# Expert stage of a two-layer model: a second place for the first matrices, and another place for the gathered rows

### What is the reference?

```python
def hierarchical_moe(h, w_group, b_group, w_expert, b_expert, w1, w3, w2):
    ...
    gates = p_grp * top_p / jnp.sum(top_p, axis=-1, keepdims=True)
    flat_e = (grp[:, None] * MOE_PER_GROUP + top_i).reshape(-1)
    ...
    def expert_block(args):
        xb, e = args
        return (jax.nn.silu(xb @ w1[e]) * (xb @ w3[e])) @ w2[e]

    ybuf = lax.map(expert_block, (xbuf.reshape(n_blocks, MOE_BLOCK, Dm), blk_e)).reshape(n_rows, Dm)
    y = ybuf[dest] * sg[:, None].astype(h.dtype)
    return jax.ops.segment_sum(y, stok, num_segments=n_tok).reshape(Bsz, L, Dm)
```

### Which lines change?

An added tile `odd_ring` holds the pair of first matrices of odd turns, with semaphores of its own; `ring[:, u, 0]` holds those of even turns. The pair for turn 1 is issued at the start of the expert stage, ahead of the store of the normalized rows. After that, the pair for turn i + 1 is issued when turn i - 1 has used its own, ahead of the second and third matrices of turn i, which are issued as before. The loops of the sync engine and of TensorE take two turns in a pass, to tell odd and even. `more_got` goes: the gathered rows of tiles 0 to 3 land in the even place of the first matrices, those of tile 4 in `first_got`.

```diff
--- before.py
+++ after.py
@@ -1396,12 +1396,14 @@
         names = ("cleared", "folded", "turned", "taken", "tail_turned", "tail_taken", "logits_made", "squared")
         self.s = {n: ph.sem(f"front_{n}") for n in names}
 
-    def load_weights(self, sp, expert, u, j):
+    def load_weights(self, sp, expert, u, j, ring=None, loaded=None):
 
         src = self.core.dram[("moe_w1", "moe_w3", "moe_w2")[j]][self.layer][bass.ds(expert, 1)]
         src = src.rearrange("a (p s) n -> (a p) (s n)", p=P) if j < 2 else src.rearrange("a (j p) n -> (a p) j n", p=P)
-        dst = self.ring[:, u, j] if j < 2 else self.ring[:, u, j].rearrange("p (j n) -> p j n", j=FF_TILES)
-        sp.dma_start(dst, src).then_inc(self.loaded[u][j], 16)
+        dst = self.ring[:, u, j] if ring is None else ring
+        if j == 2:
+            dst = dst.rearrange("p (j n) -> p j n", j=FF_TILES)
+        sp.dma_start(dst, src).then_inc(self.loaded[u][j] if loaded is None else loaded, 16)
 
     def load(self, sp):
         dram = self.core.dram
@@ -1522,6 +1524,8 @@
         hidden = ph.sb("hidden", [2 * CAP, D_FF])
         hidden_t = ph.sb("hidden_t", [P, FF_TILES, 2 * CAP])
         y_rows = ph.sb("y_rows", [2 * CAP, D])
+        odd_ring = ph.sb("odd_ring", [P, 2, FF_TILES * D])
+        odd_loaded = [ph.sem(f"odd_w0_loaded{u}") for u in range(2)]
         ps_x, ps_up, ps_y, ps_more = ([ph.ps(f"{n}{u}", [P, 512]) for u in range(2)]
                                       for n in ("ps_x", "ps_up", "ps_y", "ps_more"))
         ps_1, ps_3 = ps_up
@@ -1534,8 +1538,8 @@
         inside, row_sums, round_gates = (ph.sb(n, [P, 2, N_TILES]) for n in ("inside", "row_sums", "round_gates"))
         rows = ph.sb("rows", [P, 2, N_TILES], U32)
         first_got = front.by_token[:].rearrange("p t k n -> p (t k n)")[:, 0:4 * D].rearrange("p (g c n) -> p g c n", g=2, c=2)
-        more_got = ph.sb("more_got", [P, N_TILES - 2, 2, D])
-        got = [first_got[:, t] if t < 2 else more_got[:, t - 2] for t in range(N_TILES)]
+        got = [ring[:, t // 2, 0, 2 * D * (t % 2):2 * D * (t % 2 + 1)].rearrange("p (c n) -> p c n", c=2) for t in range(4)]
+        got.append(first_got[:, 0])
         late_gates, late_part = ph.sb("late_gates", [P, N_TILES, 2]), ph.sb("late_part", [P, N_TILES, 2])
         late_pick = ph.sb("late_pick", [P, N_TILES, 2, CAP])
         late_t = ph.sb("late_t", [2 * CAP, N_TOK])
@@ -1567,20 +1571,41 @@
         with ph.block() as block:
             @block.sync
             def _(sp):
+                def load_first(i, odd):
+                    for u in range(2):
+                        if odd:
+                            front.load_weights(sp, 2 * i + u, u, 0, odd_ring[:, u], odd_loaded[u])
+                        else:
+                            front.load_weights(sp, 2 * i + u, u, 0)
+
+                load_first(1, 1)
                 sp.wait_ge(s["scaled"], 1 + N_TILES)
                 sp.dma_start(core.hn_rows[0:full * P].rearrange("(t p) n -> p t n", p=P),
                              front.by_token[:, 0:full].rearrange("p t k n -> p t (k n)")).then_inc(rows_stored[0], 16)
                 sp.dma_start(core.hn_rows[full * P:], front.by_token[0:TAIL, full].rearrange("p k n -> p (k n)"))\
                   .then_inc(rows_stored[1], 16)
                 with sp.Fori(0, n_rounds(sp)) as r:
-                    with sp.Fori(0, TURNS) as i:
-                        n = TURNS * r + i
-
-                        with sp.If(n > 0):
-                            for u, j in LOAD_ORDER:
-                                sp.wait_ge(used[j], 1 + n)
-                                sp.nop(nofuse=True)
+                    def load_rest(i):
+                        for j in (1, 2):
+                            sp.wait_ge(used[j], 1 + TURNS * r + i)
+                            sp.nop(nofuse=True)
+                            for u in range(2):
                                 front.load_weights(sp, 2 * i + u, u, j)
+
+                    with sp.If(r > 0):
+                        sp.wait_ge(s["mixed"], 1 + N_TILES * r)
+                        sp.wait_ge(used[0], 1 + TURNS * r)
+                        sp.nop(nofuse=True)
+                        load_first(0, 0)
+                        load_first(1, 1)
+                        load_rest(0)
+                    with sp.Fori(0, TURNS // 2 - 1) as q:
+                        for i, odd in ((2 * q + 1, 0), (2 * q + 2, 1)):
+                            sp.wait_ge(used[0], 1 + TURNS * r + i)
+                            sp.nop(nofuse=True)
+                            load_first(i + 1, odd)
+                            load_rest(i)
+                    load_rest(TURNS - 1)
 
             @block.vector
             def _(dve):
@@ -1886,17 +1911,21 @@
                                                        x_rows[:, P * k:P * (k + 1)], core.ident[0:2 * CAP, 0:2 * CAP])
                         last.then_inc(s["x_turned"], 1)
 
-                    def up(j, n):
+                    def up(j, n, q=None, odd=0):
 
                         for u in range(2):
-                            pe.wait_ge(loaded[u][j], 1 + 16 * n)
+                            if j == 0:
+                                pe.wait_ge(odd_loaded[u] if odd else loaded[u][0], 1 + 16 * (TURNS // 2 * r + q + 1))
+                            else:
+                                pe.wait_ge(loaded[u][j], 1 + 16 * n)
 
                         pe.wait_ge(s["hidden_made"] if j else s["hidden_taken"], 1 + n - 1)
                         pe.nop(nofuse=True)
                         for k in range(SLOTS):
                             for u in range(2):
                                 mine = slice(CAP * u, CAP * (u + 1))
-                                last = nc.tensor.matmul(ps_up[j][mine, :], x[:, k, mine], ring[:, u, j, 512 * k:512 * (k + 1)],
+                                weights = odd_ring[:, u] if odd and j == 0 else ring[:, u, j]
+                                last = nc.tensor.matmul(ps_up[j][mine, :], x[:, k, mine], weights[:, 512 * k:512 * (k + 1)],
                                                         start=(k == 0), stop=(k == SLOTS - 1))
                         last.then_inc(used[j], 1)
 
@@ -1934,11 +1963,11 @@
 
                     sum_index(TURNS * r + 1)
                     turn_x(TURNS * r + 1)
-                    with pe.Fori(0, early) as i:
+                    def early_turn(i, q, odd):
                         n = TURNS * r + i + 1
                         pe.wait_ge(s["x_taken"], 1 + TURNS * r + i + 1)
                         pe.nop(nofuse=True)
-                        up(0, n)
+                        up(0, n, q, odd)
                         sum_index(TURNS * r + i + 2)
                         up(1, n)
                         turn_x(TURNS * r + i + 2)
@@ -1946,10 +1975,15 @@
                         pe.wait_ge(s["y_taken"], 1 + early * r + i)
                         pe.nop(nofuse=True)
                         down(n, range(2)).then_inc(used[2], 1)
+
+                    with pe.Fori(0, TURNS // 2 - 1) as q:
+                        early_turn(2 * q, q, 0)
+                        early_turn(2 * q + 1, q, 1)
+                    early_turn(TURNS - 2, TURNS // 2 - 1, 0)
                     n = TURNS * r + TURNS
                     pe.wait_ge(s["x_taken"], 1 + TURNS * r + TURNS)
                     pe.nop(nofuse=True)
-                    up(0, n)
+                    up(0, n, TURNS // 2 - 1, 1)
                     pe.wait_ge(s["late_picked"], 1 + r + 1)
                     pe.wait_ge(s["index_made"], 1 + TURNS * r + TURNS)
                     pe.nop(nofuse=True)
```

### What did one profiled run look like?

One profiled execution on the slowest core, in us unless ns is written; L12 is line 12 of the kernel. 1 busy time (PEld: TensorE's weight loads), 2 busy tenths in 40 slices (PEclk: granted clock), 3 DMA queues, 4 the chain that ended last, 5 costly groups with the idle time before them and its releaser, 6 DMA issues. The chain is left out here.

```text
span 2335.5 us, 40038 instructions
## 1 busy us (share of the span) xinstructions
PE 1863.9 (80%) x16276; PEld 1179.1 (50%) x16276; DVE 813.7 (35%) x1666; ACT 428.1 (18%) x982; POOL 186.9 (8%) x248
## 2 busy tenths in 40 slices
PE   3938999769999894887888886578967878878865
PEld 3716777449999672333333334457853333333323
DVE  5906888364444203111111113783022111111114
ACT  1103444542222112000000001332120000000001
POOL 0200000134333000000000002000000000000010
PEclk7968999759999897899989998898987999899987
DMA  2273443100000153999999994583525999999991
GB/s 102 77 188 147 141 141 113 30 9 4 4 4 4 62 235 115 376 423 423 422 421 421 423 423 176 203 288 111 188 89 193 425 421 422 420 423 424 421 418 54
DMA packets 121948, 548.20 MB, mean 235 GB/s; under 512 B 10960, under 2 KB 33488, under 8 KB 104784
## 3 DMA queue, kind: packets, MB, share of 16 engines
q1 hardware_dynamic: 107712, 495.07, 53.6%
q10 hardware_dynamic: 7056, 25.69, 2.9%
q0 software_dynamic: 7040, 25.43, 2.8%
HBM read 493.90 MB, written 51.48 MB: 234 GB/s over the span
## 5 line engine op out<-in xcount | busy, mean ns | idle before, releaser
L1899 PE MATMUL exp_ps_up<-moe_ring,exp_x 128*64 128x512 f32 x2048 | 508.7, 654 | 110.7 <-issue 106.9
L1899 PEld LDWEIGHTS exp_ps_up<-moe_ring,exp_x 128*64 128x64 f32 x2048 | 178.8, 150 | 413.0 <-issue 412.9
L1909 PE MATMUL exp_ps_y<-moe_ring,exp_hidden_t 128*64 128x512 f32 x1024 | 246.0, 635 | 64.1 <-DMA moe_ring<-in_moe_w 50.5
L1823 ACT ACT_TABLE_LOAD x30 | 38.5, 1283 | 899.5 <-PE exp_ps_up L1899 899.5
L1909 PEld LDWEIGHTS exp_ps_y<-moe_ring,exp_hidden_t 128*64 128x64 f32 x1024 | 87.9, 146 | 200.6 <-issue 200.3
L1740 DVE TENSOR_TENSOR exp_hidden<-exp_ps_up,exp_hidden 128x512 f32<-128x512 f32 x32 | 22.1, 692 | 331.5 <-PE exp_ps_up L1899 331.5
L1788 POOL DMA_INDIRECT exp_x_rows<-token_rows,exp_index x32 | 30.4, 948 | 1158.8 <-DVE exp_index L1673 1158.8
L2784 PE MATMUL glu_acc<-hn,glu_ring 128*128 128x264 f32 x512 | 117.9, 392 | 4.0 <-PEq L83 4.0
L1755 DVE COPY exp_y_rows<-exp_ps_y 128x512 f32<-128x512 f32 x60 | 38.7, 687 | 226.4 <-PE exp_ps_y L1909 226.4
L2784 PEld LDWEIGHTS glu_acc<-hn,glu_ring 128*128 128x128 f32 x512 | 98.5, 194 | 21.2 <-issue 4.1
L439 PE MATMUL att_acc<-hn,att_ring 128*128 128x272 f32 (+1 forms) x448 | 105.6, 389 | 0.0
(11 more groups left out here) (449 smaller groups left out, 2857.2 us busy)
## 6 DMA issues: line engine op xcount, KB each, us to landing
moe_ring<-in_moe_w SPq DMA_DIRECT2D x192, 2048.0 KB, 20.0
expert_rows<-exp_y_rows ACTq DMA_DIRECT2D x30, 512.0 KB, 10.2
s_f_rows<-att_f SPq DMA_DIRECT2D x32, 256.0 KB, 2.1
s_g_rows<-att_g_t SPq DMA_DIRECT2D x32, 256.0 KB, 2.1
s_g_t<-s_g_rows SPq DMA_DIRECT2D x16, 512.0 KB, 7.0
s_f<-s_f_rows SPq DMA_DIRECT2D x16, 512.0 KB, 7.1
glu_ring<-in_w_glu SPq DMA_DIRECT2D x16, 512.0 KB, 4.4
att_ring<-in_w_rw ACTq DMA_DIRECT2D x14, 512.0 KB, 3.7
```

Of the source, the lines that this page charges most:

```text
L1823: nc.scalar.activation(hidden[:, :], ps_1[0:2 * CAP, :], ACT.Silu).then_inc(s["silued"], 1)
L1899: last = nc.tensor.matmul(ps_up[j][mine, :], x[:, k, mine], ring[:, u, j, 512 * k:512 * (k + 1)], start=(k == 0), stop=(k == SLOTS - 1))
L1909: last = nc.tensor.matmul(ps_y[h][mine, :], hidden_t[:, f, mine], ring[:, u, 2, at:at + 512], start=(f == 0), stop=(f == FF_TILES - 1))
```

### How long did it take before?

| | before |
|---|---|
| median of three runs | 2339.1 us (2335.88 to 2340.35) |
| the profiled execution's own time | 2337.31 us |
| its span | 2335.5 us |
| granted TensorE clock, mean | 0.894 |
| PE busy | 1863.9 us (80%) |
| VectorE (DVE) busy | 813.7 us (35%) |
| ScalarE (ACT) busy | 428.1 us (18%) |
| bytes moved, mean rate | 548.20 MB, 235 GB/s |
| weights of the experts | 192 transfers of 2048 KB, 20.0 us from issue to landing (median) |
| store of a turn's result | 30 transfers of 512 KB, 10.2 us to landing |
| store of the normalized rows | 2 transfers of 2048 KB, 6.6 us to landing |

### Faster or slower?

Change in run time: -0.76%.

| | before | after |
|---|---|---|
| median | 2339.72 us (2335.88 to 2341.68, 4 runs) | 2321.09 us (2320.23 to 2323.67, 4 runs) |
| ratio to before | | 0.9924 (95% interval 0.9907 to 0.9941) |
| span of the profiled execution | 2335.5 us | 2318.5 us |
| granted TensorE clock, mean | 0.894 | 0.882 |

The kernel became 18.6 us faster; 26 were forecast. The page of the kernel after: its head, the DMA rate by slice, and from the groups the products with first and second matrices, which now stand in two groups: those with the added place (odd first matrices) and all the others (columns: line, engine, operation, output and input, count, then busy time and mean ns of one, then the idle time before them).

The account below looks back on a forecast made before the run. Weight transfers were taken to set the pace, DMA engines full at 422 GB/s. A gain of 14 us less 1 us of gather delay gave net 13 us in each of two layers, 26 us: 2313 us, between 2306 and 2322.

Parts of the forecast that it names:

- 14 us a layer: End of the expert stage: last turn's second and third pairs come 10 us sooner, gathers stop sharing engines; gain 14 us.
- a steady turn does not change: Middle turns: first matrices travel one turn further ahead, but bytes before every second and third matrix stay; turns not shortened.
- the early load delays the first gather by 1 us: Start of the expert stage: early load stands ahead of the normalized rows' store, delaying the gather by 1 us.
- the store's landing some 5 us later, near 905 us: Normalized rows' store, issued at 893.59 behind the early load, may land some 5 us later, near 905.
- the engines as full in all sixteen turns: Sixteen turns of an expert stage: weight transfers set the pace, DMA engines full at 422 GB/s, one pair about 10 us.
- turn 14's last matrices arrive when they did before: Near the stage's end: bytes ahead of second and third matrices stay the same, so turn 14's last arrive as now.

Follow-up runs that it names:

- the kernel with the step ahead in the middle: Kernel after, nothing loaded during routing, old load order up to turn 6, pairs of turns 7 and 8 issued together, then the new order: 2332.68 us, ratio 0.9973.

### Why the forecast of 26 us was right in direction and too high

**Main cause.** The second place lets the last turn's first pair travel a turn earlier. Between turn 14's third matrices and turn 15's, two pairs are left to load instead of three, and the gathers of the result rows no longer compete with the last pair as long. From turn 14's third product to the first matmul that spreads turn 15's result to the tokens, the kernel before took 53.6 and 56.2 us in its two layers, the kernel after 42.6 and 42.0: 25 us gained. Four kernels with the second place whose early pair was loaded elsewhere (behind the store, once the first rows were there, after turn 0's first product, in the middle) took 39.7 to 43.3 us; one with the old loads and only the new place for the gathered rows took 53.5 and 54.0. The forecast put this at 14 us a layer and had its mechanism; it measured 10.9 and 14.3. It had read its rows in the second layer alone, where turn 15's third product came 38.0 us after turn 14's, and took the same for the first, where that distance was 36.3 us. After the change it is 24.9 us in the second and 25.8 us in the first: this term was 2.8 us too large in sum.

**That a steady turn does not change** was right: from turn 4 to turn 14 one turn takes 32.3 us on average in both kernels, at 422 GB/s. PE stopped waiting ahead of the first products (0.0 us idle for those with the added place), and waited longer ahead of the second ones (up to 5.4 us). The granted clock from 1900 to 2000 us fell from 0.96 to 0.88, and the turns did not become longer.

**That the early load delays the first gather by 1 us** was the step that missed. Up to turn 14's third product the kernel after lost 6.4 and 1.4 us, where 1 us a layer was forecast. In the two profiled executions the layers gained 17.5 us together, about 8.5 less than the 26 forecast: 5.8 of them lie here, 2.8 in the gain at the end. The store of the normalized rows, queued behind 4.2 MB, landed in 12.9 and 11.7 us instead of 6.6, and the first gather was issued 3.6 and 2.2 us later. The forecast set the store's landing some 5 us later, near 905 us, and it came 6.3 and 5.1 us later (906.1 us in the first layer); so the landing was close, and what was set too small is the time from the landing to the gather: 2.3 us (906.1 to 908.4) and 2.0 us in the second layer. Before the change, with the index as the last to come, 0.9 us lay between the index and the gather (904.3 to 905.2).

In the first layer turn 0 then took 1.3 us more up to its third product (its first product 9.70 us instead of 8.94, behind a stretch, 904 to 914 us, at a granted clock of 0.50, 1.2 GHz, in both kernels); in the second layer it took 1.3 us less (8.74 us instead of 9.78), so these two cancel in the sum.

With an unused pair loaded ahead of the store and the old loops the kernel took 2344.2 us against 2337.8, so this load, with the gathered rows in their new place and two waits that this needs, costs 6 us in the two layers by itself. With the pair issued only once the first rows had landed, turn 0 started on time in both layers and the kernel took 2316.0 us.

The Trainium skill, in "DMA: Bandwidth & Descriptors", section "Queues, rings and completion order", states that a DMA engine takes the descriptors of one ring in order and goes round between rings by packets. The trace agrees with the order: behind the pair on the sync engine's queue the store took 12.9 us instead of 6.6, and 7.6 with the pair behind it. It agrees with the sharing as well: with the pair issued behind the store the engines were still moving 344 to 492 GB/s in each us from 903 to 908 us, and the gather, issued on another queue at 903.28 us, took 7.4 us instead of 4.7. That the engines change over by packets no run here shows.

**What the forecast left out: the engines were not full from the first load on.** It took the engines as full in all sixteen turns, so a pair would cost its 10 us anywhere but during routing. But with both places and nothing loaded during routing the kernel took 2320.4 us, the same as the kernel after (2321.1). About 50 to 65 us after the store's issue the kernel before moves only 217 to 235 GB/s, because PE is busy without a break (5.00 of 5 us in each of three slices) and the next loads wait for turn 0's third product; a pair issued after turn 0's first product fills that gap, for 6 to 7 of its 10 us. Issued in the middle of the stage, where the engines run at 424 GB/s, it cost 10 us a layer and the kernel took 2332.7 us. So loading during routing is worth only 2.8 to 3.6 us a layer (turn 14's third product 494.6 and 495.4 us after the store's issue with it and an undisturbed start, 498.2 without). As the change placed it, with the gather delayed, that product came at 498.9 us in the first layer, where all of this was lost, and at 495.5 in the second.

**Still open.** That turn 14's last matrices arrive when they did before did not quite hold either: even with an undisturbed start, turn 14's third product comes 2.1 and 1.3 us later than before the change. The delay is there by turn 3 and does not grow, and the second layer of the kernel with the step ahead in the middle, whose turns up to 6 load in the old order, has one of 1.1 to 1.8 us in turns 3 to 6 as well (its first layer 0.2 to 0.3), so the new order of loads is not shown to be its cause. With the first product earlier, the gather of the next rows, 0.5 MB, is issued earlier too (4.3 us ahead of the second product in turn 14 instead of 1.7), and might take its 1.2 us of the engines (0.5 MB at 422 GB/s, an estimate) ahead of the second matrices; that was not tried. Nor was the gain at the end split into the missing pair and the lesser contention with the gathers.

### What carries over to other kernels?

One more buffer in this stage, paced by its loads, did not speed up its steady part; it took one load out of the tail and put it at the start. So expect it to pay where the engines are idle at the start and the tail is a chain of load and product. Look for that idle stretch by the DMA rate in slices of 5 us: a mean over the stage hides it. And place an early load where nothing short and urgent is behind it in its queue or beside it on the engines; wait for the first rows to land, not only for the store ahead of them to be issued.

### What did the runs show of the hardware?

Putting the urgent transfer first in its queue was not enough: two weight loads of 2 MB each, issued behind the store of the rows, left its landing at 7.6 us (6.6 without them), but slowed the gather that reads those rows, on another queue, from 4.7 to 7.4 us, and turn 0 started 3.3 and 3.2 us late, against 3.6 and 1.9 with the loads in front. Of the three places, only behind the gather's landing did these 4.2 MB leave turn 0's start where it was (20.3 us after the store's issue, 20.3 and 20.4 before the change).
